# A hybrid encoder layer on 8 cores: bias and small loads on GpSimd's queue, part of h of pass 1 beside the softmax, mean squares of later passes from a token-major x

## The chip, the cores and the metric

The kernel runs as one program on the eight cores of one Trainium2 chip. The metric is the device time in microseconds of the slowest core, lower is better. Engines are called PE (TensorE), DVE (VectorE), ACT (ScalarE), POOL (GpSimd) and SP (SyncE).

## The reference, cut to what matters

```python
h = rmsnorm(x, norm_w)                       # x (T, 1024): x * rsqrt(mean(x*x) + eps) * norm_w
q, k, v, z_a, xbc, z_b, dt_raw, g_a, g_b = split(h @ w_in)
q = rmsnorm(q per head of 64); k = rmsnorm(k per head)
attn = softmax over a window of 128 keys (bias from rel_table, a sink per head) @ v
xbc = silu(causal_conv(xbc)); xs, bm, cm = split(xbc)
dt = softplus(dt_raw + dt_bias)
y, h_last = ssd_scan(xs, dt, -exp(a_log), bm, cm, h0)      # a state of 64 x 128 per head
y = gated rmsnorm((y + d_skip * xs) * silu(z_b))
x = x + (sigmoid(g_a) * (attn * silu(z_a)) @ w_o_attn + sigmoid(g_b) * y @ w_o_ssd) @ w_out
```

Each core writes y for 256 prompt tokens and 8 sample tokens. The scan's state depends on all earlier tokens, so each core also runs the x and B projections over the 1792 tokens ahead of its own.

## The kernel before, in words

Activations lie feature-major: 8 feature tiles (KT) of 128 partitions, tokens along the free axis. Every float32 product is made of two float32r parts, so a projection of a weight tile is 8 x 3 matmuls for each piece of columns (`project`, L1569, its matmuls at L1581 to L1583). A weight tile of 512 KB goes through four slots: SP loads it once the tile four places earlier has been projected (`load_w`, L481 to L488), ACT makes the high part (`high_w`, L669), DVE the low part (`low_w`, L1084), POOL that of five tiles (L587). `STREAM` is the order of the tiles: v, k, q (QK for short: two k, eight q), zb, then four passes over the earlier tokens, each with B (2), x (8), and in pass 1 also C (2), then za, ga, oa, gb, ob, out.

**h.** A pass has two column blocks of x (`PASS_BLOCKS`; 258 columns each in passes 1 and 3, 194 in 2 and 4), in two buffers that alternate. For each block: ACT squares x (`square`, L678), DVE sums the squares over the 8 feature tiles (`sum_squares`, L1096), PE averages over partitions (`mean`, L1606), ACT takes Ln and Exp (`root`, L693, L694), DVE refines by one Newton step of three instructions (`refine`, L1102 to L1104, called from `rstd`), DVE scales x in eight instructions (`scale`, L1119), ACT makes the high part (`high_h`, L684) and DVE the low part (`low_h`, L1128). Blocks of pass 1 are handled inside the QK loop (`FIRST_...` tables). Those of pass p+1 are handled inside pass p, at the step that the tables `NEXT_SQUARE`, `NEXT_MEAN`, `NEXT_ROOTS`, `NEXT_RSTD`, `NEXT_SCALE`, `NEXT_HIGH` and `NEXT_LOW` name (steps 0 to 11 are B, B, x0 to x7, C, C).

**QK loop.** At step i PE projects tile i and then averages the squares of tile i-1 (L1651). ACT squares tile i (L709), makes the high part of a weight tile three places on, then takes Ln and Exp of tile i-1 (L717, L718). DVE makes a low part of a weight, refines (L1102 to L1104) and scales (L1141, L1144; for k L1149) into q_n or k_n, which frees the PSUM bank that tile i+4 takes. After the loop DVE copies k_s (L1467).

**Softmax.** Five units of 64 queries. PE makes scores (L1666), DVE adds the bias and finds the maximum (`biased`, L1162 to L1170), ACT takes the exponentials (`exps`), DVE divides (`normalised`, L1178), PE transposes (L1676) and multiplies by v (L1687). Between them PE makes zb3 to zb7 and the three pieces of the dt projection of pass 1 (L1705, L1706), all of which share one PSUM bank, so each waits until ACT has copied the one before.

**The order of the queues.** Everything is written out by hand per engine. SP first loads x, constants and four weights, then w_dt, cached k and v, writes `rel_dram` (the bias rows, 64 times repeated; L516), issues two weight loads, waits for `rel_dram` (L521), reads the bias from it in eight DMAs (L526, L529), and goes on with the weights. In the passes each step of DVE's loop is: three conv taps (`taps`, L1253), `weigh_x` (L1267), dt tables of a pass (`dt_bias`, `dt_tables` in two stages from L1201 and from L1210 to L1219, `dt_decays`, `dt_weights`), `add_state`, `low_w`, then the work on h. Each of ACT's: copies from PSUM (L761), silu of the tile before (L787), the first tap (L775), dt exponentials, `high_w`, `keep_b` (L796), roots, `high_h`, `square`. PE's: `project`, `turn` of tile i-2 (L1749), `make_state` of i-3 (L1762), `cumulate` of the dt tables (L1726), `mean`, and the dt projection of the next pass behind the tile that `DT_BEHIND` names. POOL keeps conv tails in pass 1 (L580 to L582) and loads x of passes 3 and 4 (L595).

## Time and profile before

| what | us |
|---|---|
| median of 3 timed runs | 688.21 (687.9 to 700.51) |
| the profiled execution | 686.93 |
| its span, on core 3, the slowest | 685.4 |
| spans of the other cores | 674.9 to 682.8 |

The span goes from the first to the last instruction of the slowest core. The views used below read that core's trace: a stretch's row gives how long each engine was busy and the clock that TensorE was granted as a share of the full one (1.00 is 2.4 GHz, half of it 1.2 GHz); a row of waits gives who waited for whom; a row in order of time gives the start, the duration, the engine and line, and what was written from what.

### The profile page before, as it was taken

Reading aid. Unit: us, or ns where it says so; the run is one execution under the profiler, and the core shown is the slowest. Engines: PE = TensorE matmul, PEld = TensorE weight load, DVE = VectorE, ACT = ScalarE, POOL = GpSimd, SP = SyncE. Lnnn points to the kernel's source line nnn. Section 1 sums busy time; section 2 is a strip of 40 time slices with the busy share of each in tenths; the row PEclk is TensorE's granted clock in tenths of the full one; section 3 lists DMA queues with packets and bytes.
Section 4 is the critical chain, followed back from the end, with each engine's and each line's share of the span. In section 5 each row is a group of like instructions: output and inputs, shape, how many; then the busy total and the mean of one; then the engine's idle time right before and its main releaser. Section 6 shows DMA issues by size and latency. Waiting matters only on the chain.

```text
span 685.4 us, 13138 instructions; the slowest of 8 cores (674.9 to 685.4 us)
## 1 busy us (share of the span) xinstructions
PE 623.9 (91%) x4508; PEld 594.3 (87%) x4508; DVE 467.7 (68%) x813; ACT 355.2 (52%) x627; POOL 40.6 (6%) x66
## 2 busy tenths in 40 slices
PE   6979786999899999887898999999997989998897
PEld 5878776889899999887798999999996979998897
DVE  4756998621886764898928897677779783547654
ACT  4535453852855445576437563665476443274431
POOL 0000000321000001000010000200011110100000
PEclk9998898999999999998899999999999999899999
DMA  8784354112111113422242221842443433348452
GB/s 229 183 153 160 107 160 120 62 63 62 61 33 63 33 62 106 145 94 68 87 120 98 58 68 62 206 137 93 124 125 92 125 117 100 93 132 288 138 180 97
DMA packets 32096, 77.14 MB, mean 113 GB/s; under 512 B 3536, under 2 KB 16000, under 8 KB 32032
## 3 DMA queue, kind: packets, MB, share of 16 engines
q1 hardware_dynamic: 30368, 69.93, 33.9%
q0 software_dynamic: 1664, 6.39, 3.6%
q8 instruction: 37, 0.61, 0.4%
q14 instruction: 27, 0.22, 0.1%
HBM read 71.98 MB, written 4.05 MB: 111 GB/s over the span
## 4 chain that ended last, share of the span: by engine, by line
PE 50%; DVE 18%; issue 10%; DMA 10%; ACT 9%; SPq 1%; DVEq 1%; ACTq 0%; POOL 0%; POOLq 0%
PE banks L1581 13%; PE banks L1582 13%; PE banks L1583 13%; DMA w_lo_f<-w_tiles 6%; DVE shared L1253 4%; DVE w_lo L1084 3%; DMA rel_dram<-shared 2%; PE banks L1762 2%; ACT w_hi L669 2%; DMA ho_hi_f<-x_t 2%; DVE hp_f L1119 2%; PE banks L1749 1%; PE banks L1705 1%; PE banks L1706 1%; ACT shared L775 1%
## 5 line engine op out<-in xcount | busy, mean ns | idle before, releaser
L1581 PE MATMUL banks<-hp,w_hi 128*128 128x258 f32 (+2 forms) x544 | 169.1, 311 | 3.7 <-DVE hp_f L1403 2.0
L1084 DVE TENSOR_TENSOR w_lo<-w_lo_f,w_hi 128x1024 fp32r<-128x1024 f32 x105 | 129.2, 1232 | 59.9 <-ACT w_hi L669 58.7
L669 ACT ACTIVATE w_hi<-w_lo_f 128x1024 fp32r<-128x1024 f32 x110 | 115.5, 1051 | 96.7 <-DMA w_lo_f<-w_tiles 96.5
L1582 PE MATMUL banks<-hp,w_hi 128*128 128x258 f32 (+2 forms) x544 | 165.3, 304 | 0.0
L1583 PE MATMUL banks<-hp,w_lo 128*128 128x258 f32 (+2 forms) x544 | 165.1, 303 | 0.0
L1253 DVE SCALAR_TENSOR_TENSOR shared<-shared,params_sb 128x385 f32<-128x385 f32 (+3 forms) x126 | 95.9, 761 | 89.6 <-POOL shared L582 49.3
L1581 PE MATMUL banks<-ho_hi,w_hi 128*128 128x264 f32 (+3 forms) x432 | 135.3, 313 | 4.2 <-DVE shared L1149 1.3
L1582 PE MATMUL banks<-ho_lo,w_hi 128*128 128x264 f32 (+3 forms) x432 | 130.2, 301 | 0.0
L1583 PE MATMUL banks<-ho_hi,w_lo 128*128 128x264 f32 (+3 forms) x432 | 130.1, 301 | 0.0
L1581 PEld LDWEIGHTS banks<-hp,w_hi 128*128 128x128 f32 x544 | 105.1, 193 | 4.5 <-issue 4.3
L1582 PEld LDWEIGHTS banks<-hp,w_hi 128*128 128x128 f32 x544 | 104.9, 193 | 0.1
L1583 PEld LDWEIGHTS banks<-hp,w_lo 128*128 128x128 f32 x544 | 104.6, 192 | 0.0
L1581 PEld LDWEIGHTS banks<-ho_hi,w_hi 128*128 128x128 f32 x432 | 85.8, 199 | 8.7 <-issue 8.2
L1582 PEld LDWEIGHTS banks<-ho_lo,w_hi 128*128 128x128 f32 x432 | 85.9, 199 | 0.9 <-issue 0.5
L1583 PEld LDWEIGHTS banks<-ho_hi,w_lo 128*128 128x128 f32 x432 | 85.3, 197 | 0.0
L761 ACT ACTIVATE shared<-banks 128x258 f32<-128x258 f32 (+3 forms) x72 | 29.9, 418 | 73.7 <-PE banks L1583 73.4
L1581 PE MATMUL banks<-at_hi,w_hi 128*128 128x264 f32 x128 | 39.5, 309 | 2.9 <-DVE shared L1418 1.8
L775 ACT ACTIVATE shared<-shared,params_sb 128x385 f32<-128x385 f32 (+3 forms) x42 | 34.6, 824 | 8.4 <-ACT shared L761 7.4
L1582 PE MATMUL banks<-at_lo,w_hi 128*128 128x264 f32 x128 | 38.6, 301 | 0.0
L1583 PE MATMUL banks<-at_hi,w_lo 128*128 128x264 f32 x128 | 38.3, 300 | 0.0
L787 ACT ACTIVATE shared<-shared 128x512 f32<-128x512 f32 (+1 forms) x40 | 22.9, 573 | 23.5 <-DVE shared L1253 23.4
L1762 PE MATMUL banks<-shared 128*128 128x128 f32 x224 | 31.2, 280 | 1.3 <-DVE shared L1267 1.3
(224 smaller groups left out, 897.0 us busy)
## 6 DMA issues: line engine op xcount, KB each, us to landing
w_lo_f<-w_tiles SPq DMA_DIRECT2D x110, 512.0 KB, 3.6
hp_f<-x_t SPq DMA_DIRECT2D x2, 1032.0 KB, 12.8
hp_f<-x_t POOLq DMA_DIRECT2D x2, 1032.0 KB, 10.1
hp_f<-acs_dram POOLq DMA_DIRECT2D x2, 1024.0 KB, 13.1
hp_f<-x_t SPq DMA_DIRECT2D x2, 776.0 KB, 6.7
hp_f<-x_t POOLq DMA_DIRECT2D x2, 776.0 KB, 9.5
rel_dram<-shared SPq DMA_DIRECT2D x2, 656.0 KB, 11.6
shared<-x_t SPq DMA_DIRECT2D x1, 1056.0 KB, 9.9
```

The costliest lines, as they stand in the source:

```text
L669: act.activation(w_hi[:, i % SLOTS, :, :], w_raw[:, i % SLOTS, :, :], ACT.Copy).then_inc(S["w_hi_ready"], 1)
L761: act.activation(pre[:, slot, at:at + n], bank_of(s)[:, 0:n], ACT.Copy).then_inc(S["act_emptied"], 1)
L775: act.activation(acc[:, i % 3, H0:at], pre[:, slot, H0:at], ACT.Identity, bias=conv_wb[:, c, TAPS:TAPS + 1], scale=conv_wb[:, c, H0:TAPS]) ...
L787: last = act.activation(acc[:, i % 3, LEAD:PASS_COLS[p]], acc[:, i % 3, LEAD:PASS_COLS[p]], ACT.Silu)
L1084: dve.tensor_tensor(w_lo[:, i % SLOTS, :, :], w_raw[:, i % SLOTS, :, :], w_hi[:, i % SLOTS, :, :].bitcast(FP32), ALU.subtract).then_inc(S[ ...
L1119: last = dve.scalar_tensor_tensor(h[:, k, :], x[:, k, :], params[:, A_NORM + k:A_NORM + k + 1], mean_place(b)[1], ALU.mult, ALU.mult)
L1253: ins = dve.scalar_tensor_tensor(acc[:, i % 3, H0:n], pre[:, slot, j:n - H0 + j], conv_wb[:, c, j:j + 1], acc[:, i % 3, H0:n], ALU.mult, A ...
L1581: pe.matmul(out, w_hi[:, w, k, :], hi[:, k, :], start=k == 0, stop=False)
L1582: pe.matmul(out, w_hi[:, w, k, :], lo[:, k, :], start=False, stop=False)
L1583: mm = pe.matmul(out, w_lo[:, w, k, :], hi[:, k, :], start=False, stop=k == KT - 1)
L1705: pe.matmul(bank_of(s)[0:2 * NH, 0:n], w_dt[:, k, :], hi[:, k, :], start=k == 0, stop=False)
L1762: mm = pe.matmul(banks[:, 5 + i % 2, 0:P], b_tok[:, p % 2, m, g * P:(g + 1) * P], xw[:, i % 2, m, :], start=m == 0, stop=m == PASS_TILES[p ...
```

## The change

- **Queues.** w_dt, cached k and v, their copies to the outputs, the two `rel_dram` writes and the eight bias reads go from SP's queue to POOL's, after two blocks of x are squared. SP's weight loads follow one another.
- **QK.** ACT squares the Exp result into the buffer of squares (`qk_sq`), so that DVE refines in two instructions rather than three. The buffer stays in use until DVE has read it: ACT's square of tile i now waits for `qk_rstd_made` of tile i-2, rather than for PE's average of it. `high_w(AHEAD + 1)` comes after the first square.
- **h of pass 1.** `rstd` and `scale` of the second block and `low_h` of both leave the QK loop: `rstd` and half of `scale` stand ahead of the first softmax unit, the other half behind the second `biased`, both `low_h` in units 0 and 1. `high_h(second)` stands on ACT behind `exps(1)`. zb5 and zb6 come in units 0 and 1, the dt pieces in units 2 to 4.
- **Mean squares of passes 2 to 4.** ACT's squares of x and DVE's sums and refinements go. POOL loads ten tiles of 128 tokens x 1024 features (512 KB each, token-major) one after the other in pass 1, ACT squares each with an accumulated sum (`square_row`, steps 0 to 9), POOL makes -3 + mean times r squared from a power of -1/2 and spreads the result on a diagonal (`row_roots`, `spread_pass`), PE multiplies ones by it, and ACT copies the product from PSUM in place of Ln and Exp.
- **Order.** The work on pass 2's h comes three steps later in pass 1 (`NEXT_LATER`), and the dt projection of pass 2 behind C1 rather than behind x6; its tables, sums and weights follow two to three steps later.

```diff
@@ -137,7 +139,16 @@
-DT_BEHIND = {("x", KT - 2, _p - 1): _p for _p in range(2, PASSES + 1)} | {("zb", ZB_BEFORE + 1, 0): 1}
+TILE_OF = {p: PASS_START[p] // P for p in PASS_TILES}
+ROW_ORDER = ([TILE_OF[2] + m for m in range(PASS_TILES[2])] + [TILE_OF[2] - 1]
+             + [TILE_OF[3] + m for m in range(PASS_TILES[3] - 1)] + [TILE_OF[3] - 1]
+             + [TILE_OF[4] + m for m in range(PASS_TILES[4] - 1)])
+STAT_AT = {tile: i for i, tile in enumerate(ROW_ORDER)}
+DT_BEHIND = {("x", KT - 2, _p - 1): _p for _p in range(2, PASSES + 1)} | {("zb", ZB_BEFORE + 3, 0): 1}
+DT_BEHIND = {("C", 1, 1) if p == 2 else t: p for t, p in DT_BEHIND.items()}
@@ -465,15 +480,16 @@
-    NEXT_SQUARE, NEXT_MEAN, NEXT_HIGH, NEXT_LOW = {0: 0, 1: 1}, {2: 0, 3: 1}, {5: 0, 6: 1}, {6: 0, 7: 1}
-    FIRST_MEANS, FIRST_ROOTS, FIRST_HIGH = {0: 0, 1: 1}, {0: 0, 1: 1}, {4: 0, 7: 1}
-    FIRST_SCALE, FIRST_LOW = {1: 0, 4: 1}, {5: 0}
+    NEXT_MEAN, NEXT_HIGH, NEXT_LOW = {2: 0, 3: 1}, {5: 0, 6: 1}, {6: 0, 7: 1}
+    FIRST_MEANS, FIRST_ROOTS, FIRST_HIGH = {0: 0, 1: 1}, {0: 0, 1: 1}, {4: 0}
+    FIRST_SCALE = {1: 0}
-    NEXT_RSTD, NEXT_SCALE = {3: 0, 4: 1}, {3: (0, (0,)), 4: (0, (1,)), 5: (1, (0, 1))}
+    NEXT_LATER = {p: 3 if p == 1 else 0 for p in PASS_TILES}
+    NEXT_SCALE = {3: (0, (0,)), 4: (0, (1,)), 5: (1, (0, 1))}
-        p, j = t[2], PASS_STEP[t]
+        p, j = t[2], PASS_STEP[t] - NEXT_LATER[t[2]]
@@ -505,31 +521,7 @@
-            sp.dma_start(w_dt_raw[:, :, :].rearrange("p k n -> p (k n)"), w_dt_in).then_inc(M["w_dt_in"], 16)
-            sp.dma_start(k_s[:, :, 0:CHUNK], cached_k.rearrange("p (g n) -> p g n", g=NKV)).then_inc(M["cached_k_in"], 16)
-            sp.dma_start(v_win[0:CHUNK, UNITS - 1, :], cached_v).then_inc(M["cached_v_in"], 16)
-            sp.dma_start(k_kept, cached_k_rows).then_inc(M["kv_out"], 16)
-            sp.dma_start(v_kept, cached_v).then_inc(M["kv_out"], 16)
-            sp.wait_ge(S["rel_copied"], 1)
-            for h in range(2):
-                sp.dma_start(rel_dram[:, h * 32:(h + 1) * 32, :],
-                             rel_rows.unsqueeze(1).to_broadcast([NH, 32, RELS])).then_inc(M["rel_out"], 16)
-            load_w(SLOTS)
-            load_w(SLOTS + 1)
...
-            for i in range(SLOTS + 2, len(STREAM)):
+            for i in range(SLOTS, len(STREAM)):
@@ -605,13 +598,96 @@
+            def load_small():
+                pool.dma_start(w_dt_raw[:, :, :].rearrange("p k n -> p (k n)"), w_dt_in).then_inc(M["w_dt_in"], 16)
+                pool.dma_start(v_win[0:CHUNK, UNITS - 1, :], cached_v).then_inc(M["cached_v_in"], 16)
+                pool.dma_start(k_s[:, :, 0:CHUNK], cached_k.rearrange("p (g n) -> p g n", g=NKV)).then_inc(M["cached_k_in"], 16)
+                pool.dma_start(k_kept, cached_k_rows).then_inc(M["kept_out"], 16)
+                pool.dma_start(v_kept, cached_v).then_inc(M["kept_out"], 16)
+            def load_bias():
+                pool.wait_ge(S["rel_copied"], 1)
+                for h in range(2):
+                    pool.dma_start(rel_dram[:, h * 32:(h + 1) * 32, :],
+                                   rel_rows.unsqueeze(1).to_broadcast([NH, 32, RELS])).then_inc(M["rel_out"], 16)
+                pool.wait_ge(M["rel_out"], 32)
...
...
+            def load_row(i):
+                if i < len(ROW_ORDER):
+                    if i:
+                        pool.wait_ge(S["rows_squared"], i)
+                    pool.dma_start(row_tile[:, :], x_rows_in[ROW_ORDER[i] * P:(ROW_ORDER[i] + 1) * P, :])\
+                        .then_inc(M["rows_in"], 16)
+            def row_roots(i, n):
+                total, mean, r, t = (row_stats[:, j, i:i + n] for j in range(4))
+                pool.wait_ge(S["rows_squared"], i + n)
+                own(pool.tensor_scalar(mean, total, 1.0 / D, EPS, ALU.mult, ALU.add))
+                own(pool.tensor_tensor(r, mean, minus_half[:, 0:n], ALU.pow))
+                own(pool.tensor_tensor(t, r, r, ALU.mult))
+                own(pool.tensor_tensor(t, t, mean, ALU.mult))
+                own(pool.tensor_scalar(t, t, 1.0, -3.0, ALU.mult, ALU.add))
+            def spread_root(at, columns, tile):
+                i, n = STAT_AT[tile], columns.shape[1]
+                return pool.tensor_scalar(spread[:, at:at + n], columns, row_stats[:, 3, i:i + 1],
+                                          row_stats[:, 2, i:i + 1], ALU.mult, ALU.mult)
+            def spread_pass(p):
+                pool.wait_ge(S["mean_made"], PASS_BLOCKS[p][0])
+                if TILE_OF[p]:
+                    spread_root(0, ident[:, P - LEAD:P], TILE_OF[p] - 1)
+                else:
+                    pool.memset(spread[:, 0:LEAD], 0.0)
+                for m in range(PASS_TILES[p]):
+                    last = spread_root(LEAD + m * P, ident, TILE_OF[p] + m)
+                last.then_inc(S["spread_ready"], 1)
+            pool.wait_ge(S["squared"], 2)
+            load_small()
+            load_bias()
+            pool.wait_ge(M["consts_in"], 16)
+            load_row(0)
+                if t[2] == 1:
+                    load_row(PASS_STEP[t] + 1)
+                    if PASS_STEP[t] == ROW_GROUPS[0]:
+                        row_roots(0, ROW_GROUPS[0])
+                        spread_pass(2)
+                    if t == ("C", 1, 1):
+                        row_roots(*ROW_GROUPS)
+                if 1 < t[2] < PASSES and PASS_STEP[t] == 0:
+                    spread_pass(t[2] + 1)
@@ -668,13 +744,14 @@
+            def square_row(i):
+                act.wait_ge(M["rows_in"], 16 * (i + 1))
+                act.activation(row_tile[:, :], row_tile[:, :], ACT.Square, accum_out=row_stats[:, 0, i:i + 1])\
+                    .then_inc(S["rows_squared"], 1)
-                for p in range(3, PASSES + 1):
-                    if b in PASS_BLOCKS[p]:
-                        act.wait_ge(S["proj_done"], used_at[AT["x", KT - 1, p - 2]])
@@ -690,6 +767,9 @@
+                if b >= PASS_BLOCKS[2][0]:
+                    act.activation(out, psum, ACT.Copy).then_inc(S["rstd_made"], 1)
+                    return
@@ -705,7 +785,7 @@
-                    act.wait_ge(S["qk_mean_made"], i - 1)
+                    act.wait_ge(S["qk_rstd_made"], i - 1)
@@ -715,7 +795,8 @@
-                act.activation(out, out, ACT.Exp, scale=-0.5).then_inc(S["qk_root_made"], 1)
+                own(act.activation(out, out, ACT.Exp, scale=-0.5))
+                act.activation(qk_sq[:, i % 2, 0:n], out, ACT.Square).then_inc(S["qk_root_made"], 1)
@@ -955,9 +1036,10 @@
-            high_w(AHEAD + 1)
+                if i == 0:
+                    high_w(AHEAD + 1)
@@ -976,17 +1058,18 @@
+            high_h(second)
-                if u < len(PIECES["dt", 0, 1]):
-                    copy_dt(1, [u])
+                if u < 2:
+                    zb_copy(ZB_BEFORE + 2 + u)
+                    high_w(AT["zb", ZB_BEFORE + 2 + u, 0] + AHEAD)
-                    zb_copy(u + 2)
-                    high_w(AT["zb", u + 2, 0] + AHEAD)
+                    copy_dt(1, [u - 2])
@@ -1009,13 +1092,13 @@
-                if p < PASSES and j == NEXT_ROOTS:
+                if p < PASSES and j == NEXT_ROOTS + NEXT_LATER[p]:
-                if next_block(NEXT_SQUARE, t):
-                    square(next_block(NEXT_SQUARE, t))
+                if p == 1 and j < len(ROW_ORDER):
+                    square_row(j)
@@ -1113,7 +1196,9 @@
-                if b not in IN_PSUM:
+                if b >= PASS_BLOCKS[2][0]:
+                    dve.wait_ge(x_in[b], 16)
+                elif b not in IN_PSUM:
@@ -1130,7 +1215,9 @@
-                refine(qk_ms[:, i % 2, 0:n], banks[:, 6 + i % 2, 0:n], "qk_rstd_made")
+                r, t = qk_ms[:, i % 2, 0:n], qk_sq[:, i % 2, 0:n]
+                own(dve.scalar_tensor_tensor(t, banks[:, 6 + i % 2, 0:n], EPS, t, ALU.add, ALU.mult))
+                dve.scalar_tensor_tensor(r, t, -3.0, r, ALU.add, ALU.mult).then_inc(S["qk_rstd_made"], 1)
@@ -1460,20 +1547,22 @@
-                if i in FIRST_LOW:
-                    low_h(PASS_BLOCKS[1][FIRST_LOW[i]])
-            low_h(second)
+            rstd(second)
+            scale(second, range(KT // 2))
+            scale(second, range(KT // 2, KT))
+                if u < 2:
+                    low_h(PASS_BLOCKS[1][u])
@@ -1491,13 +1580,9 @@
-                if next_block(NEXT_SQUARE, t):
-                    sum_squares(next_block(NEXT_SQUARE, t))
-                if next_block(NEXT_RSTD, t):
-                    rstd(next_block(NEXT_RSTD, t))
-                if p < PASSES and j in NEXT_SCALE:
-                    block, halves = NEXT_SCALE[j]
+                if p < PASSES and j - NEXT_LATER[p] in NEXT_SCALE:
+                    block, halves = NEXT_SCALE[j - NEXT_LATER[p]]
@@ -1593,16 +1678,22 @@
-                pe.wait_ge(S["summed"], b + 1 - sum(other < b for other in IN_PSUM))
+                if b < PASS_BLOCKS[2][0]:
+                    pe.wait_ge(S["summed"], b + 1 - sum(other < b for other in IN_PSUM))
+                else:
+                    pe.wait_ge(S["spread_ready"], (b - PASS_BLOCKS[2][0]) // 2 + 1)
-                    pe.wait_ge(S["rstd_made"], b - 1)
+                    pe.wait_ge(S["rstd_made"], max(b - 1, PASS_BLOCKS[2][0] if b >= PASS_BLOCKS[2][0] else 0))
+                if b >= PASS_BLOCKS[2][0]:
+                    pe.matmul(mean_place(b)[0], ones, spread[:, c:c + n], start=True, stop=True).then_inc(S["mean_made"], 1)
+                    return
@@ -1889,10 +1980,10 @@
-                if u < len(PIECES["dt", 0, 1]):
-                    project_dt(1, [u])
+                if u < 2:
+                    project(("zb", ZB_BEFORE + 2 + u, 0))
-                    project(("zb", u + 2, 0))
+                    project_dt(1, [u - 2])
```

## Rows read from the trace of the kernel before

**Rows 1.** The page, busy time of each engine

```profile
PE 623.9 (91%) x4508; PEld 594.3 (87%) x4508; DVE 467.7 (68%) x813; ACT 355.2 (52%) x627; POOL 40.6 (6%) x66
```

**Rows 2.** Stretches of core 3: length, then busy time by engine, clock, DMA share

```profile
31.00:46.00 15.00, 15.00 (x103) 14.92 (x102) 8.73 (x6) 5.21 (x7) 0.00 (x0) 1.00 0.83 118
...
46.00:126.00 80.00, 62.19 (x408) 56.76 (x406) 62.79 (x108) 42.63 (x94) 3.29 (x2) 0.85 0.48 143
...
156.00:280.00 124.00, 121.61 (x922) 119.33 (x923) 78.47 (x122) 63.09 (x111) 10.22 (x39) 1.00 0.23 72
280.00:346.00 66.00, 54.24 (x290) 50.52 (x289) 56.89 (x94) 39.04 (x53) 0.00 (x0) 0.87 0.23 75
346.00:420.00 74.00, 70.98 (x567) 70.15 (x566) 57.22 (x103) 42.68 (x66) 1.75 (x2) 0.98 0.28 86
```

**Rows 3.** The waits of TensorE: total us, times, longest

```profile
PE banks L1749 <- ACT shared L787: 4.2, 1, 4.2
...
PE banks L1651 <- ACT shared L709: 3.9, 1, 3.9
...
PE banks L1726 <- DVE tables L1219: 4.7, 4, 1.5
```

**Rows 4.** SyncE's queue in order of time: start us, us, line

```profile
37.35 4.47 SPq L487 DMA_DIRECT2D w_lo_f<-w_tiles  x2
...
51.02 18.58 SPq L487 DMA_DIRECT2D w_lo_f<-w_tiles  x6
```

**Rows 5.** The chain that ended last, 28 to 60 us

```profile
30.96 14.66 DMA rel_dram<-shared
```

**Rows 6.** VectorE in order of time, QK stage

```profile
78.56 0.43 DVE L1102 TENSOR_TENSOR newton<-shared 128x264 f32<-128x264 f32 x1
...
80.19 0.48 DVE L1141 SCALAR_TENSOR_TENSOR shared<-banks,params_sb,shared 128x256 f32<-128x256 f32 x1
...
82.41 3.27 DVE L1119 SCALAR_TENSOR_TENSOR hp_f<-hp_f,params_sb,mean_sq 128x258 f32<-128x258 f32 x8 [0.18 <-DVE mean_sq L1104]
...
103.19 0.28 DVE L1467 COPY shared<-shared 128x256 f32<-128x256 f32 x1
```

**Rows 7.** TensorE in order of time, QK stage

```profile
79.70 0.61 PE L1651 MATMUL banks<-shared,consts_sb 128*128 128x264 f32 x2
...
83.05 0.60 PE L1651 MATMUL banks<-shared,consts_sb 128*128 128x264 f32 x2
```

**Rows 8.** ScalarE in order of time, QK stage, first and last of four instructions

```profile
80.01 0.39 ACT L709 ACTIVATE shared<-banks 128x264 f32<-128x264 f32 x1 [4.02 <-PE banks L1583]
...
81.82 0.43 ACT L718 ACTIVATE shared<-shared 128x264 f32<-128x264 f32 x1
```

**Rows 9.** VectorE in order of time, around the first softmax unit

```profile
108.55 2.30 DVE L1128 TENSOR_TENSOR hp<-hp_f,hp 128x2064 fp32r<-128x2064 f32 x1
110.77 1.22 DVE L1162 TENSOR_TENSOR shared<-banks,shared 128x1024 f32<-128x1024 f32 x1
```

**Rows 10.** Groups of VectorE, each shape apart

```profile
L1096 DVE TENSOR_REDUCE column_sums<-hp_f 128x258 f32<-128x2064 f32 x4 | 15.5, 3913 | 0.0
...
L1096 DVE TENSOR_REDUCE column_sums<-hp_f 128x194 f32<-128x1552 f32 x4 | 11.9, 2982 | 0.0
```

**Rows 11.** VectorE in order of time, pass 2

```profile
274.87 0.18 DVE L1201 TENSOR_SCALAR tables<-tables 128x48 f32<-128x48 f32 x1
...
281.76 0.83 DVE L1210 SCALAR_TENSOR_TENSOR tables<-tables 128x48 f32<-128x48 f32 x3
...
337.03 2.30 DVE L1128 TENSOR_TENSOR hp<-hp_f,hp 128x2064 fp32r<-128x2064 f32 x1
```

**Rows 12.** DMA issues: count, KB each, us from issue to landing

```profile
w_lo_f<-w_tiles SPq DMA_DIRECT2D x110, 512.0 KB, 3.6
...
hp_f<-x_t POOLq DMA_DIRECT2D x2, 1032.0 KB, 10.1
...
hp_f<-state_in POOLq DMA_DIRECT2D x1, 512.0 KB, 18.2
```

More of the change, by code:

```diff
@@ L82 @@
 C_EPS = C_FIRST + 1
-NCONST = C_EPS + 1
+C_HALF = C_EPS + 1
+ROW_GROUPS = (4, 6)
+NCONST = C_HALF + max(ROW_GROUPS)
 A_NORM, A_QW, A_KW, A_CONV = 0, KT, KT + 1, KT + 2
@@ L137 @@
 BLOCK_COLS = COLS_A // 2
-DT_BEHIND = {("x", KT - 2, _p - 1): _p for _p in range(2, PASSES + 1)} | {("zb", ZB_BEFORE + 1, 0): 1}
+TILE_OF = {p: PASS_START[p] // P for p in PASS_TILES}
+ROW_ORDER = ([TILE_OF[2] + m for m in range(PASS_TILES[2])] + [TILE_OF[2] - 1]
+             + [TILE_OF[3] + m for m in range(PASS_TILES[3] - 1)] + [TILE_OF[3] - 1]
+             + [TILE_OF[4] + m for m in range(PASS_TILES[4] - 1)])
+assert len(ROW_ORDER) == sum(ROW_GROUPS) == TILE_OF[1]
+STAT_AT = {tile: i for i, tile in enumerate(ROW_ORDER)}
+DT_BEHIND = {("x", KT - 2, _p - 1): _p for _p in range(2, PASSES + 1)} | {("zb", ZB_BEFORE + 3, 0): 1}
+DT_BEHIND = {("C", 1, 1) if p == 2 else t: p for t, p in DT_BEHIND.items()}
 def segments():
@@ L389, in build_program @@
     names = ("w_hi_ready w_lo_dve w_lo_pool proj_done act_emptied dve_emptied "
-             "fill_ready warmed squared summed mean_made root_made rstd_made scaled h_hi_ready h_ready "
+             "fill_ready warmed rows_squared spread_ready pool_own squared summed mean_made root_made rstd_made scaled h_hi_ready h_ready "
              "qk_squared qk_mean_made qk_root_made qk_rstd_made k_s_ready "
@@ new lines, in load_bias @@
+            def load_bias():
[4 more added lines that the diff above has]
+                pool.wait_ge(M["rel_out"], 32)
+                for h in range(2):
+                    for par in range(2):
+                        head = (2 * h + par) * CHUNK * RELS
+                        blocks = slice(par * NKV, (par + 1) * NKV)
+                        pool.dma_start(bias[h * CHUNK:(h + 1) * CHUNK, blocks, :],
+                                       bass.AP(rel_dram.tensor, head + CHUNK - 1,
+                                               [[RELS - 1, CHUNK], [4 * CHUNK * RELS, NKV], [1, P]])).then_inc(M["bias_in"], 16)
+                        pool.dma_start(bias_s[h * MINE:(h + 1) * MINE, blocks, :],
+                                       bass.AP(rel_dram.tensor, head + NREL + MINE - 1,
+                                               [[RELS - 1, MINE], [4 * CHUNK * RELS, NKV], [1, P]])).then_inc(M["bias_in"], 16)
@@ new lines, in _, with own @@
+            chain = [0]
+            def own(ins):
+                chain[0] += 1
+                ins.then_inc(S["pool_own"], 1)
+                pool.wait_ge(S["pool_own"], chain[0])
+            def load_row(i):
[4 more added lines that the diff above has]
+                        .then_inc(M["rows_in"], 16)
@@ L1994, in constants @@
     out[:, C_EPS] = EPS
+    out[:, C_HALF:C_HALF + max(ROW_GROUPS)] = -0.5
     out[:, C_FIRST] = NEG if core == 0 else 0.0
```

26 lines of the change are left out of this document (10 added, 16 removed).

## The prediction

> **What bounds the kernel now.** I read the page first: TensorE is busy 623.9 us, 91% of the span, VectorE 68%, ScalarE 52% [rows 1]. So work taken from the other engines counts only where TensorE waits for them. The table of stretches shows where that is. In pass 1 (156 to 280) TensorE is full, 121.6 of 124 us at full clock, VectorE 78.5: nothing taken from VectorE there can show. Between 46 and 126 (QK and the start of the softmax) TensorE has 62.2 of 80 us at a granted clock of 0.85, VectorE 62.8. In pass 2 (280 to 346) it has 54.2 of 66 at 0.87, and VectorE 56.9, nearly all. In pass 3 it has 71.0 of 74 [rows 2]. Of the waits of TensorE, one of 3.9 us is for the first square of QK, one of 4.2 in pass 2 is for a silu that stood behind VectorE's sums, and four of at most 1.5 are for the dt tables, 4.7 together [rows 3]. The change touches these three stretches. I then read each in order of time.
>
> **QK, the start.** The weight tile of q2 is issued at 51.02, because SP waits for the write of rel_dram, which ran 14.7 us from 30.96, and then issues eight bias reads [rows 4, 5]. It landed 4.7 us later, near 55.7, and ScalarE and VectorE, whose queues have it ahead of the first roots, went on from there. In the changed kernel it is issued when the first k tile is projected, an estimated 4 us after the loads at 37.35, near 41.5. Ends for its landing: 45.1 with the 3.6 us of a weight load [rows 12], and 55.7 as now. The DMA engines are 83% busy with rel_dram from 31 to 46 [rows 2], two other tiles are ahead, and rel_dram slows too, as it shares; I take 48.5. The chain of roots starts 7.4 us earlier (ends 0 and 10.6).
>
> The Trainium skill, page "DMA: Bandwidth & Descriptors", section "Issuing engines are not separate DMA queues", says that transfers started by different engines run on the same 16 DMA engines and interleave, and that another issuer saves only issue time. By that rule alone the sum would keep the interleaving, which helps a small transfer behind a long one, and lose the rest; what it would do here as a case of its own is rival B.
>
> **QK, the loop.** Now VectorE sets the pace. Its refinement takes three instructions, from 78.56 to the scale at 80.19, 0.54 each, and a q tile with its weight subtraction 3.28 us [rows 6]. TensorE could do one in 3.35 (79.70 to 83.05) [rows 7], hardly more. One instruction goes, 0.54 x 8, and a second block of x goes (refine 1.6, scale 3.3) [rows 6], and a low part of 2.3 [rows 9]. If only VectorE mattered this would be 11.4 us. But the change adds a wait: ScalarE's square of tile i waits for VectorE's refinement of i-2, and behind it in ScalarE's queue stand the high part of a weight and the root of i-1, which VectorE's next refinement needs. That is a ring. Its length: from the start of the square to the end of Exp 2.24 us (80.01 to 82.25) [rows 8], the new square as the other one 0.39, with a gap 0.1, two hand-overs of 0.1, two instructions of VectorE 0.97: 3.9 us per tile, more than either engine needs. From the end of the first block the eight q tiles then take 2.7 (nothing to wait for), 4.0, 4.5 (ScalarE also makes a high part of h), four times 3.9, and 1.9 for the last (no square ahead of it): 28.7 us. Now it is 7 x 3.28 + 2.25 + 4.9 + 2.2 = 32.3 up to 103.19 [rows 6, 9]. Gain 3.6 (ends: 1.5, if a ring costs 4.2; 7.5, if it goes at TensorE's 3.35). With 7.4 and 0.2 from the k tiles, k_s is copied 11.2 us earlier, near 92.
>
> **Softmax.** Ahead of the first bias addition (110.77) stands a low part of 2.3 [rows 9]; then there stand a refinement and half a scale, 1.6 + 1.6. The weight parts ahead of it follow TensorE's zb tiles and come 11.7 us earlier, so the bias addition comes 10.8 earlier. The other half of the scale (1.6) is hidden by zb4 on TensorE, with about 1.5 us to spare; without that cover it costs 1.6. ScalarE's high part of the second block comes ahead of its copy of zb4, and zb5 waits for that copy, as all share one bank. VectorE's low part of the same block takes 2.3 [rows 9]; I take 1.9 for ScalarE, and nothing hides it; another 0.4 goes where ScalarE's exponentials crowd behind it. Pass 1 starts 8.5 us earlier. The bias itself is needed only near 100; its ten DMAs on POOL, at issue to landing of 10.1 [rows 12], are in by 70, and cost nothing.
>
> **Pass 1.** VectorE loses sums and refinements, ScalarE two squares, and TensorE is full [rows 2]. Ten squares of rows (an estimated 1.3 us each) come to ScalarE, whose load is 63 of 124 us. POOL makes nine small instructions at 0.6 us (its mean on the page) [rows 1], 5.5 us, within a step of some 10, and each is waited for one step later. I take 0 (ends -1 and +1).
>
> **Pass 2.** Out go two sums of 3.9 [rows 10] and two refinements of 1.6: 11.0 us of VectorE. In come the dt tables of this pass, which now lie beside the C tiles of pass 1: 3.1 us from 274.87 and 2.4 from 281.76 [rows 11], and ScalarE's exponentials with two table loads between. The dt projection behind C1 also waits for VectorE's last low part, some 1.9 us. So B0 ends 2.2 us later than now. From there VectorE is chained to ScalarE (taps, bias, exp, tables, taps, tables), about 14.5 us to the last table, while TensorE has work for 10.3: it waits 4.2 for `cumulate` rather than at most 1.5 [rows 3], and I give the tile behind it 1.6 more for a lower clock. Step by step on VectorE: B0 is done at 293.2, B1 298.8, x0 304.1, x1 312.3 (half a scale with it), x2 318.2, x3 325.2 (a whole scale), x4 331.2, x5 337.2 (a low part each). Now x5 is done at 339.3 with the low part from 337.03, which releases the dt projection of pass 3 [rows 11]. That is 2.1; I take 2.5, as ScalarE has two table loads less. Ends: 0 if the table chain takes all, 11 if all that is removed shows.
>
> **Pass 3.** The first sum of 3.0 [rows 10] stands ahead of the taps of B1, and two waits follow from there, for `weigh_x` and of 1.5 for the tables [rows 3]. TensorE is idle 3.0 us in the whole stretch, and its clock of 0.98 costs up to 1.5 [rows 2]. The 3.0 go, and I take 1.0 of the clock. Gain 4.0 (ends 2.5 and 6.0, both sums).
>
> **The sum.** 8.5 + 0 + 2.5 + 4.0 = 15.0 us. The profiled execution took 686.93, span 685.4 and 1.5 around it; so 671.9. The median of the runs is 1.3 above the profiled execution: 673.2, and I forecast 673. A measurement of this kernel can tell about 2% from no change, that is below 674.4 or above 702.
>
> **Rivals.**
> A. VectorE's removed work shows in full. For it: VectorE is busy 56.9 of 66 us in pass 2, and TensorE has 11.8 us idle there [rows 2]. Against it: the chain through ScalarE above. QK then gains 4 more, and pass 2 another 8: 661.
> B. The transfers are no earlier. The DMA engines are the limit (0.83 busy [rows 2]), the write of rel_dram takes all they have whoever issues it, and q2 lands near 55 as now. For it: the two loads at 37.35 [rows 4] stood behind it. Against it: from 46 on nothing holds the engines, and the tile is issued 9.5 us sooner. It takes 7.4 away: 680.6. [...]
> C. Slower: the row loads. Each is issued by POOL only after ScalarE has squared the one before, and ScalarE waits for it in every step, ahead of its copies from PSUM. A step of pass 1 has 124 / 12 = 10.3 us; landing, square and hand-overs need L + 2.2. It decides from L = 8.1. With L = 10.1, as of the 1032 KB loads [rows 12], nine steps lose 2.0 each, 18 in all, and the kernel is at 691; with 18.2, as the last load behind others, 9 x 10.1 = 91 and some 764. Against it: a weight of the same 512 KB lands in 3.6 [rows 12], and the queue is empty there.
> D. It does not do what it says: the ring of QK costs what the shorter refinement gives, 4.2 rather than 3.9 per tile and worse behind the blocks; then QK gives the start alone: 676.
>
> **How the numbers follow.** Forecast 0.53 (alone 667 to 679), A 0.20, B 0.14, C 0.05, D 0.08. The range 659 to 684 leaves out C's worse half and the joined bounds of A. Faster by over 2%: A and rather more than half of the forecast, 0.55; within 2%: 0.40; slower 0.05.
>
> **What would show it.** Right: the weight load of q2 issued near 41.5 and landed before 50; q tiles of VectorE spaced 3.9 with idle time before L1103's successor, for ScalarE; k_s near 92; pass 1 starting near 147.6; a wait of about 4 for the dt tables in pass 2 and TensorE waiting for the last low part still; no wait for tables of over 1 in pass 3; ScalarE not waiting for rows. Wrong: q tiles at 3.4 or less, a pass 2 shorter by more than 6, or row loads landing after 8 us.

## The result, and the profile after

The changed kernel is 1.2% faster: the ratio of its time to that of the kernel before is 0.988, 95% interval 0.9833 to 0.9928; its profiled execution took 679.68 us, the runs of the kernel before that belong beside it 687.9 and 688.21. A second set of runs gave 0.9908 (0.9875 to 0.9942). That is 6 to 8 us, where 15 were forecast. The direction held, the size did not. (In some executions the cores of one die show a lower clock and the time is some per cent longer; ratios are of the others alone, of which e9_all below has only one, so that it has no ratio.)

The page's first line and the stretches of core 6, which ended last. The columns of a stretch are its length, busy time of TensorE, its weight loads, VectorE, ScalarE and GpSimd, the granted clock, the share of the DMA engines and GB/s:

```profile
PE 615.8 (91%) x4508; PEld 588.2 (87%) x4508; DVE 439.4 (65%) x779; ACT 355.5 (52%) x643; POOL 69.5 (10%) x114
```

```profile
31.00:46.00 15.00, 15.00 (x111) 14.94 (x110) 11.39 (x8) 7.91 (x12) 1.31 (x2) 1.00 0.71 73
46.00:126.00 80.00, 61.21 (x409) 57.60 (x408) 56.05 (x96) 44.29 (x100) 7.15 (x9) 0.87 0.51 153
159.00:284.00 125.00, 119.92 (x909) 117.44 (x910) 71.92 (x110) 67.60 (x125) 26.86 (x67) 1.00 0.35 114
284.00:350.00 66.00, 56.13 (x315) 52.92 (x314) 45.92 (x90) 35.08 (x51) 0.83 (x2) 0.90 0.24 73
350.00:425.00 75.00, 75.00 (x617) 73.72 (x616) 53.90 (x101) 41.07 (x64) 3.85 (x6) 1.00 0.29 92
```

Beside [rows 1, 2]: VectorE lost 28 us of work, 6.7 of them in QK and 11 in pass 2. TensorE has no idle time left in pass 3 (75.0 of 75). But between 46 and 126 it is as badly fed as before: 61.2 us of 80 now, 62.2 then. The waits of TensorE (total us, times, longest):

```profile
PE banks L1666 <- DVE w_lo L1167: 7.8, 4, 4.4
...
PE banks L1817 <- DVE tables L1306: 6.2, 3, 4.2
PE banks L1757 <- DVE shared L1249: 5.3, 1, 5.3
...
PE banks L1742 <- ACT shared L789: 4.6, 4, 3.3
PE banks L1796 <- DVE hp L1213: 4.2, 2, 2.5
PE banks L1666 <- ACT at_hi_f L916: 2.8, 2, 2.2
```

The first is the key. Its longest, 4.4 us, is q0 waiting for the low part of its weights, and the chain of work that ended last goes through it:

```profile
40.15 11.68 DMA w_lo_f<-w_tiles
51.97 1.06 ACT w_hi L745
53.13 1.24 DVE w_lo L1167
```

The wait is new in name only. Before the change ScalarE's queue had the high part of q0's weights ahead of the first square, so the 3.9 us that TensorE waited for that square [rows 3] were a wait for the same load. In ScalarE's order of time, before:

```profile
48.49 1.06 ACT L669 ACTIVATE w_hi<-w_lo_f 128x1024 fp32r<-128x1024 f32 x1 [10.75 <-DMA w_lo_f<-w_tiles]
49.58 0.50 ACT L709 ACTIVATE shared<-banks 128x392 f32<-128x392 f32 x1
```

A load of 512 KB that lands in 3.7 us elsewhere took 11.68. The queue of GpSimd and the DMA issues (count, KB each, us from issue to landing) say what stood beside it:

```profile
33.91 1.31 POOL L613 DMA_DIRECT2D rel_dram<-shared  x2 [12.37 <-ACT shared L1028]
49.95 0.64 POOL L620 DMA_DIRECT2D shared<-rel_dram  x1 [14.72 <-DMA rel_dram<-shared]
```

```profile
w_lo_f<-w_tiles SPq DMA_DIRECT2D x110, 512.0 KB, 3.7
row_tile<-x_rows POOLq DMA_DIRECT2D x10, 512.0 KB, 3.8
hp_f<-x_t SPq DMA_DIRECT2D x2, 1032.0 KB, 13.2
```

The write of rel_dram ran until 49.4 (14.72 us of waiting on GpSimd, 14.66 on SyncE before [rows 5]), and no weights landed before it had ended, however early they were issued. They did not even share the DMA engines with it. This is core 6 from 40.5 to 48, with three weight loads of SyncE issued (at 40.15, 40.59 and 45.00) and none landed; SyncE's queue (q1, hardware_dynamic) has no row, and GpSimd's (q0) has all the packets. Its row gives packets, MB and the share of the 16 engines' time:

```profile
DMA packets 158, 0.75 MB, mean 99 GB/s; under 512 B 16, under 2 KB 16, under 8 KB 158
q0 software_dynamic: 158, 0.75, 97.1%
```

The other cores read the same within their write. The rows x_rows land in 3.8 us, as fast as weights.

Two executions can't be laid over each other by the clock: the cores of one kernel differ by up to 3.5 us in their opening already. So I took, on each core, the time of the last matmul of a tile from the trace, and the medians over eight cores of the differences. This table serves for all that follows (us; x7.2 is the last x tile of pass 2, and "to end" goes from x7 of pass 4 to the last matmul):

```
                   k1-q1  q1-q3  q3-q7 q7-zb2 zb2-zb4 zb4-zb7 zb7-x7.2 pass 3 pass 4  to end
before              14.1    8.6   23.1   12.1    18.8    31.6    194.8   78.4   56.4   189.1
changed             14.1    6.7   19.9   12.1    19.9    34.4    193.0   73.2   56.6   191.5
f1_changed          13.9    6.7   19.9   12.1    20.3    34.4    193.7   73.2   56.6   194.2
e3_sp_queue         13.0    9.6   20.3   12.1    20.2    34.4    193.8   73.2   56.6   191.3
e2_copies16          7.6    7.0   20.3   12.1    21.7    34.4    194.1   73.2   56.6   191.3
e6_rel_late          7.6    6.7   25.6   11.2    21.5    34.4    194.2   73.2   56.6   189.8
e1_no_ring          13.9    6.7   18.1    9.6    24.9    34.4    194.3   73.2   56.6   192.3
e8_x_late           14.4    6.7   18.0    9.6    20.3    34.4    194.9   73.2   56.6   191.9
e10_ring_x_late     13.8    6.7   19.8   11.9    17.7    35.9    193.8   73.2   56.6   195.2
e5_zb_first         14.1    6.7   19.8   12.1    21.4    33.8    194.6   73.2   56.6   191.4
e7_dt_first         14.2    6.7   19.8   12.1    22.4    34.4    190.4   73.2   56.6   189.9
e4_sums_back        13.8    6.7   20.0   11.9    21.6    34.4    195.7   79.4   56.4   193.9
f2_all               7.6    6.7   18.5    9.6    19.2    33.8    190.4   73.2   56.6   194.0
```

From k1 to x7 of pass 4 the kernel went from 439.0 us to 429.7 (431.2 in f1_changed). The medians of the larger parts: from k1 to zb2 57.8 before, 52.8 after; from zb2 to zb7 50.3 before, 54.2 and 55.4 after; passes 1 and 2 together 1.8 or 1.1 less; pass 3 5.2 less. The last 190 us, which the change does not touch, differ by core and by execution (below) and blur the whole by some us.

### The profile page after: what moved, and what is told of

Its sections match the earlier page's. It is cut to its first block, busy times and chain, and to the rows that moved or that the text cites. A ratio compares the mean times of both kernels' runs of the same rounds, so it can differ in the third digit from the quotient of the medians.

```text
span 677.4 us, 13146 instructions; the slowest of 8 cores (664.0 to 677.4 us)
## 1 busy us (share of the span) xinstructions
PE 615.8 (91%) x4508; PEld 588.2 (87%) x4508; DVE 439.4 (65%) x779; ACT 355.5 (52%) x643; POOL 69.5 (10%) x114
## 3 DMA queue, kind: packets, MB, share of 16 engines
q1 hardware_dynamic: 27248, 67.60, 31.6%
## 4 chain that ended last, share of the span: by engine, by line
PE 58%; DVE 15%; ACT 10%; issue 9%; DMA 6%; DVEq 1%; POOL 0%; ACTq 0%; SPq 0%; POOLq 0%
PE banks L1666 15%; PE banks L1667 14%; PE banks L1668 14%; DMA w_lo_f<-w_tiles 5%; DVE shared L1340 3%; ACT w_hi L745 2%; DVE w_lo L1167 2%; PE banks L1853 2%; PE banks L1840 1%; DVE hp_f L1204 1%; PE banks L1796 1%; DMA ho_hi_f<-x_t 1%; PE banks L1797 1%; ACT shared L856 1%; PE banks L1943 1%
## 5 line engine op out<-in xcount | busy, mean ns | idle before, releaser
L1666 PE MATMUL banks<-hp,w_hi 128*128 128x258 f32 (+2 forms) x544 | 167.2, 307 | 2.8 <-DVE w_lo L1167 2.4
L1667 PE MATMUL banks<-hp,w_hi 128*128 128x258 f32 (+2 forms) x544 | 163.7, 301 | 0.0
L1666 PEld LDWEIGHTS banks<-hp,w_hi 128*128 128x128 f32 x544 | 103.3, 190 | 3.7 <-issue 3.4
L1667 PEld LDWEIGHTS banks<-hp,w_hi 128*128 128x128 f32 x544 | 103.2, 190 | 0.1
L1668 PEld LDWEIGHTS banks<-hp,w_lo 128*128 128x128 f32 x544 | 103.0, 189 | 0.0
## 6 DMA issues: line engine op xcount, KB each, us to landing
hp_f<-x_t POOLq DMA_DIRECT2D x2, 1032.0 KB, 11.7
```

Of the source, the lines that this page charges most:

```text
L1666: pe.matmul(out, w_hi[:, w, k, :], hi[:, k, :], start=k == 0, stop=False)
L1667: pe.matmul(out, w_hi[:, w, k, :], lo[:, k, :], start=False, stop=False)
L1668: mm = pe.matmul(out, w_lo[:, w, k, :], hi[:, k, :], start=False, stop=k == KT - 1)
```

## The experiments

Ratios are to the kernel before, with their 95% intervals. What separates the theories is mostly the table.

**The queue undone.** The changed kernel with bias and small loads back on SyncE, in the order and with the waits of the kernel before.

```
-            pool.wait_ge(S["squared"], 2)
-            load_small()
-            load_bias()
...
+            sp.wait_ge(S["rel_copied"], 1)
...
-            for i in range(SLOTS, len(STREAM)):
+            for i in range(SLOTS + 2, len(STREAM)):
```

> The changed kernel with only the queue undone: bias and small loads on SyncE's queue, as in the kernel before. Theory 1 (the move to POOL's queue brings only what SyncE spent on issuing eight reads, since the write of rel_dram holds the engines): q2's weights land 2 to 3 us later, q0 and q1 as in the changed kernel, the end of q3 is 0 to 2 us later, and the whole 0 to 2 slower. The recorded prediction gave the move 7.4. Rival (the move costs something, as POOL's issues and SyncE's now interleave and q3's weights land among the reads): the whole equal or faster than the changed kernel.

Ratio 0.9925 (0.9893 to 0.9958). From k1 to zb2 it takes 54.9 us instead of 52.8: the queue is worth 2.1 us. (It brings 2.9 between q1 and q3 and costs 1.1 ahead of q1.) The chain of work of its slowest core shows both halves of the story, the write that no weight load gets past and the eight reads that SyncE then issued (48.74 to 53.98) before q2:

```profile
34.03 14.64 DMA rel_dram<-shared
48.68 0.02 issue
...
54.07 5.02 DMA w_lo_f<-w_tiles
```

**A quarter of the write.** rel_dram with 16 copies of the table; the skewed read then goes in groups of 16 partitions.

```
-    rel_dram = dram("rel_dram", [NH, CHUNK, RELS], "Internal")
+    COPIES = 16
+    rel_dram = dram("rel_dram", [NH, COPIES, RELS], "Internal")
...
+                        for at in range(0, CHUNK, COPIES):
+                            pool.dma_start(bias[h * CHUNK + at:h * CHUNK + at + COPIES, blocks, :],
+                                           bass.AP(rel_dram.tensor, head + CHUNK - 1 - at,
+                                                   [[RELS - 1, COPIES], [4 * COPIES * RELS, NKV], [1, P]]))\
```

> The changed kernel, but rel_dram holds 16 copies of the table instead of 64, so that its write is a quarter of the bytes, and the bias is read by 20 DMAs of 16 partitions instead of 8. Theory 1 (the weights of q0 and q1 are issued at 40 but land at 52 and 53, since the write of rel_dram has the DMA engines until 49.4, whoever issues it): the write takes about 4 us instead of 15, q0's weights land near 44, TensorE's wait of 4.4 for the low part of q0 goes, and QK starts 4 to 7 us earlier; the kernel gains 4 to 7. Rival (VectorE's two sums of squares of 3.9 each until 45, or ScalarE's queue, would hold q0's low part back as much): the weights land near 44 and q0 is not more than 1 us earlier. Second rival (the twenty small reads cost POOL and the engines what is saved): q2 and q3 no earlier.

Ratio 0.9804 (0.9775 to 0.9833). Its DMA issues:

```profile
w_lo_f<-w_tiles SPq DMA_DIRECT2D x110, 512.0 KB, 3.6
...
rel_dram<-shared POOLq DMA_DIRECT2D x1, 328.0 KB, 5.0
```

q0's weights landed 3.8 to 5.6 us after their issue (11.7 to 12.0 in the changed kernel), the wait for q0 is gone, and q1 ends 6.5 us earlier (7.6 for 14.1). So VectorE's sums, the rival, did not hold it. From k1 to zb2 it takes 47.1 us for 52.8, and of these 5.7 us 3.7 to 5.2 are left at x7 of pass 4, as zb2 to zb4 is longer. This is the start that the forecast had put at 7.4, and it comes with fewer bytes in the write; the queue alone did not bring it. Whether 16 copies on SyncE's queue would do as well was not run.

**The same write later**, behind the landing of q3's weights.

```
                 pool.wait_ge(S["rel_copied"], 1)
+                pool.wait_ge(w_in[3], 32)
```

> The changed kernel, with the write of rel_dram (all 64 copies) held back until the weights of q3 have landed. Theory 1 (it is the bytes of this write that hold whatever shares the DMA engines with it, wherever it stands): the weights of q0 to q3 land within 5 us of their issue and q1 ends 6 us earlier, as with 16 copies; but the weights of q4 to q6 are issued beside the write and land 8 to 11 us after their issue, more than the three tiles of 3.35 us that are loaded ahead, so TensorE waits there and q7 ends 2 to 5 us later than with 16 copies. Rival (the write was only in the way of the start): q7 as early as with 16 copies.

Ratio 0.9876 (0.9826 to 0.9926). The start is as short as with 16 copies, and the price comes back: q3 to q7 takes 25.6 us for 20.3. The chain of its slowest core has one weight load of

```profile
61.67 15.19 DMA w_lo_f<-w_tiles
```

Theory 1 held in both halves; only the delay of the loads beside the write was longer than its 8 to 11 us. Beside 16 copies, the write cost 5.7 us up to q7 at the start and 4.8 here (k1 to q7: 35.0, 40.7 and 39.8).

**No ring.** The square of the root goes to a buffer of its own, so ScalarE's square of tile i waits for the mean of i-2 again.

```
+    qk_r2 = words(at + 4 * HO, 2, HO)
...
-                    act.wait_ge(S["qk_rstd_made"], i - 1)
+                    act.wait_ge(S["qk_mean_made"], i - 1)
```

> The changed kernel, but ScalarE writes the square of the first root into a buffer of its own (words behind qk_ms that nothing else uses in this stage), so that its square of tile i waits for TensorE's mean of i-2 again, as before the change, and not for VectorE's refinement of i-2. Theory 1 (the ring that the prediction named is what spaces the q tiles by 3.9 us, and it also holds TensorE while VectorE scales the first block of x): q tiles go at TensorE's pace of 3.35, the wait of 4.5 us between the projections of q3 and q4 shrinks by 2 or more, and from the end of q1 to the end of q7 it takes 23 us instead of 26.6; the whole kernel gains about 3. Rival (the pace is set by TensorE or by VectorE's own work, and the ring has slack): from q1 to q7 still 26 to 27, and the whole unchanged.

Ratio 0.9887 (0.9857 to 0.9917): nothing on the whole. In the changed kernel the ring is plain. ScalarE's square and TensorE's mean (3.3 us) wait while VectorE scales the block of x, and after it VectorE's weight parts stand 3.9 us apart:

```profile
73.29 0.39 ACT L789 ACTIVATE shared<-banks 128x264 f32<-128x264 f32 x1 [5.65 <-DVE shared L1220]
```

```profile
87.01 1.23 DVE L1167 TENSOR_TENSOR w_lo<-w_lo_f,w_hi 128x1024 fp32r<-128x1024 f32 x1 [0.80 <-ACT w_hi L745]
...
90.94 1.23 DVE L1167 TENSOR_TENSOR w_lo<-w_lo_f,w_hi 128x1024 fp32r<-128x1024 f32 x1 [0.80 <-ACT w_hi L745]
```

Without it k1 to zb2 takes 48.7 us, 4.1 less: 1.8 of them between q1 and q7, where theory 1 had 3.6, and the rest behind q7. Then zb2 to zb4 takes 24.9 for 19.9, and pass 1 starts no earlier. Neither theory had this. The chain of its slowest core names it, the weights of zb5 and behind them the first bias addition:

```profile
94.91 11.17 DMA w_lo_f<-w_tiles
...
111.88 1.15 DVE shared L1250
```

SyncE issued a 1032 KB load of x for pass 2 (behind zb4's weights) just ahead of them. VectorE's queue has zb5's low part ahead of the bias addition, so that one waited 9.2 us in all.

**No ring, and x for pass 2 later.**

```
-                for b, t in zip(PASS_BLOCKS[2], (("zb", 4, 0), ("zb", 6, 0))):
+                for b, t in zip(PASS_BLOCKS[2], (("x", 0, 1), ("x", 2, 1))):
```

> The run without the ring, and besides the two loads of x for pass 2 (1032 KB each) are issued behind the weight loads of x0 and x2 of pass 1 instead of behind those of zb4 and zb6: the scale of pass 2 needs them only in the second half of pass 1, since the mean squares no longer come from them. Theory 1 (without the ring QK ended 3.9 us earlier, but the first bias addition waited for the weights of zb5, which lay behind a 1032 KB load of x in the same queue and landed at 99.9, 6 us after their issue): they land 3.6 us after their issue, the first bias addition is 3 to 4 us earlier than in the changed kernel, zb4 ends 20 us after zb2 instead of 25, pass 1 starts 3 to 4 us earlier than in the changed kernel, and the whole gains 3 to 4 over it. Rival (the softmax starts late for another reason, such as the copies to both halves of k or the bias): zb4 ends 24 or 25 us after zb2 as without the ring alone.

Ratio 0.9775 (0.9707 to 0.9843). The same place in the chain, on its slowest core:

```profile
95.13 3.75 DMA w_lo_f<-w_tiles
...
104.67 1.15 DVE shared L1250
```

zb2 to zb4 is back at 20.3; k1 to zb7 takes 103.6 us for 107.0 to 108.2, and theory 1 held. The next run says how much of this is the load's.

**x for pass 2 later, ring kept.** The same edit of the load alone.

> The changed kernel with one edit: the two loads of x for pass 2 behind the weight loads of x0 and x2 of pass 1. Theory 1 (in the changed kernel, too, they hold the weights of zb4 and zb5 back, by an amount that differs between executions): the weights of zb5 land 3.6 us after their issue on every core, zb4 ends 19 to 20 us after zb2, and the whole is 0 to 2 us below the changed kernel. Rival (with the ring the weights of zb5 have time enough): no difference in this stretch.

Ratio 0.99 (0.9864 to 0.9937), not to be told from the changed kernel. zb5's weights landed 3.5 to 4.2 us after their issue on all cores, against 4.6 to 5.8 in the changed kernel's first profile and 5.1 to 8.1 in its second. k1 to zb7 is 106.1, that is 0.9 to 2.1 less, and beside 103.6 it leaves 2.5 us to the ring. zb2 to zb4 fell to 17.7, more than theory 1 had, but zb4 to zb7 rose to 35.9 and took 1.5 of it back. So alone the ring's removal brings nothing, the later load 0.9 to 2.1, both together 3.4 to 4.6.

**zb4's copy first.**

```
-            high_h(second)
             zb_copy(ZB_BEFORE + 1)
             high_w(AT["zb", ZB_BEFORE + 1, 0] + AHEAD)
+            high_h(second)
```

> The changed kernel with one order changed: ScalarE copies zb4 and makes the high part of the weight behind it before it makes the high part of the second block of h, not after. Theory 1 (zb5 waits 2.2 us for the copy of zb4 because 1.9 us of high part stand ahead of it, as the prediction had it): this wait goes, and pass 1 starts 1.5 to 2.2 us earlier. Rival (the 1.9 us only move: copy_turned and the exponentials behind it come as late, and attend waits instead): pass 1 starts within 0.5 of the changed kernel.

Ratio 0.9855 (0.9789 to 0.992). TensorE's waits, which were 2.8 (longest 2.2) and 1.3 (longest 0.7):

```profile
PE banks L1767 <- DVE shared L1265: 2.0, 2, 1.3
...
PE banks L1666 <- ACT at_hi_f L916: 1.0, 2, 0.6
```

zb4 to zb7 falls by 0.6 only, 33.8 for 34.4. The rival was nearly right: the wait goes, and the softmax's next one takes most of it.

**The bias of dt first in pass 2.**

```
                 p, j = t[2], PASS_STEP[t]
+                if DT_FROM.get(i) == 2:
+                    dt_bias(2)
                 taps(t)
```

> The changed kernel with one order changed: in pass 2 VectorE adds the bias of dt ahead of the taps of B0, not behind them, so that ScalarE's exponentials and the tables start while VectorE would wait for B0. Theory 1 (TensorE's wait of 4.2 us for the tables of pass 2 is the chain from the dt projection through VectorE and ScalarE, as the prediction had it): the tables are ready about 2.3 us earlier, the wait falls to about 2, and pass 2 is 2 us shorter. Rival (the chain is held by ScalarE's copies and table loads, or something else is late behind the tables): pass 2 unchanged within 0.5.

Ratio 0.9787 (0.9688 to 0.9885). The wait for the tables and TensorE's clock in the pass:

```profile
PE banks L1819 <- DVE tables L1306: 4.0, 3, 1.9
```

```profile
284.00:350.00 66.00, 58.45 (x333) 55.34 (x332) 47.11 (x92) 36.14 (x54) 3.31 (x6) 0.92 0.24 73
```

The longest wait fell from 4.2 to 1.9, and zb7 to x7.2 by 2.6 to 3.3: the wait, and some clock given back (0.92 for 0.90).

**The mean squares undone**, with squares, sums and refinements of passes 2 to 4 as before, and pass 2's dt projection behind x6.

```
-    NEXT_LATER = {p: 3 if p == 1 else 0 for p in PASS_TILES}
+    NEXT_LATER = {p: 0 for p in PASS_TILES}
...
-                if p == 1 and j < len(ROW_ORDER):
-                    square_row(j)
+                if next_block(NEXT_SQUARE, t):
+                    square(next_block(NEXT_SQUARE, t))
...
+                if next_block(NEXT_SQUARE, t):
+                    sum_squares(next_block(NEXT_SQUARE, t))
```

> The changed kernel with only the mean squares of passes 2 to 4 undone: ScalarE's squares and VectorE's sums and refinements of the blocks as before, no row loads, the dt projection of pass 2 behind x6 of pass 1 as before. Theory 1 (the mean squares are nearly all of what the change brought: 1.4 us in passes 1 and 2 together and 5.2 in pass 3): from the end of zb7 to the end of x7 of pass 2 some 195 us instead of 193.6, pass 3 78.4 instead of 73.2, and the whole 6.6 slower, that is about the time of the kernel before. Rival (part of it comes from passes that start at another clock, not from the work removed): pass 3 within 2 us of the changed kernel's.

Ratio 1.0009 (0.9977 to 1.004): the time of the kernel before. Two of its waits in the passes:

```profile
PE banks L1823 <- DVE shared L1340: 8.6, 7, 3.1
PE banks L1680 <- DVE column_sums L1167: 5.9, 3, 3.9
```

zb7 to x7.2 takes 195.7 (2.0 to 2.7 more) and pass 3 79.4 (6.2 more). So the mean squares, with the order of pass 1 that was changed for them and is undone here too, are worth 8 to 9 us. That is all that the change brought on the whole: ahead of the passes this run keeps the rest of the change, gains 5.5 us up to zb2 (52.3 for 57.8) and loses about as much from there to zb7.

**Five edits together**: 16 copies, no ring, x later, zb4's copy first, the bias of dt first.

> The changed kernel with five edits together: 16 copies in rel_dram, no ring, the loads of x for pass 2 later, zb4 copied before the high part of the second block, and the bias of dt ahead of the taps of B0 in pass 2. If the parts add up: 5.2 (16 copies, measured) and 3 to 4 (ring with late x) and 1.5 to 2 and 2, that is 11 to 13 us below the changed kernel, near 669. Rival (they share the same slack in the softmax, where zb5 to zb7 are bound by the exponentials): 6 to 8 below it.

One execution of 660.56 us, with 416.2 us from k1 to x7 of pass 4. It ran again beside the changed kernel.

> The five edits together once more, beside the changed kernel on the same chip. Theory 1 (the parts add up, as one execution of 660.6 had it): 2 to 3% below the changed kernel, a ratio to the kernel before near 0.96. Rival (that execution was a lucky one of its cores' offsets): a ratio of 0.97 or more.

Ratio 0.9662 (0.9607 to 0.9717), against 0.9908 for the changed kernel beside it: 2.5% faster than that. From k1 to x7 of pass 4 it takes 415.4 us for 431.2, 15.8 less, more than the 11 to 13 expected of the parts. A piece of the difference can be seen: with 16 copies alone zb5's weights landed 5.1 to 9.3 us after their issue and zb2 to zb4 took 21.7, so part of that gain was eaten by the load of x; here they landed after 3.4 to 4.5 and it takes 19.2. The rest of the surplus has no run of its own.

> The changed kernel itself once more, beside the combination. Its ratio to the kernel before should be 0.988 again (0.983 to 0.993), and its profile tells how far a stage differs between two executions of one kernel: from k1 to zb2 52.8 us, pass 3 73.2, both within 0.5; from zb2 to zb4 19.9 in the first execution, but 21 to 25 in other kernels with the same code there, so here anything from 19.9 to 23.

That run gave the second ratio above, and in the table no section of it up to x7 of pass 4 is more than 0.7 from the first profile.

## Why the prediction was wrong

The step that failed is **"QK, the start"**: it let q2's weights share the DMA engines with the write of rel_dram. It put their landing at 48.5 with "ends 45.1 and 55.7", and took 7.4 us (by its own numbers 7.2). On core 6 they were issued at 45.00, when k0 was done, as foreseen, but landed at 54.64, 9.6 us later; q0's, issued at 40.15, landed at 51.83. On core 3, where q0's load is issued at 37.27 as before the change, k_s is copied at 96.6: "near 92" was foreseen, and before it was 103.2. The queue was worth 2.1 us (e3_sp_queue), and in place of a share the trace shows that nothing of SyncE's queue moved while the write of the other queue ran.

The error was in the reading of [rows 2, 5]: I had 83% busy DMA engines and a write of 14.66 us in hand, and still let the small load win a share of them. Two rows hinted at it. The 3.9 us before the first square were a wait for q0's load behind the write, and that load, issued at 37.35, took 11.0 us. But it stood in the write's own queue then, so it could not tell whether another queue would get past.

The miss of 5.3 us was rival B, to which I gave 0.14. B's 680.6 also comes near the measured time, in part by luck: it has nothing gained at the start, where 2.1 us were, and the softmax as forecast, where 1.2 to 2.4 more were lost. The Trainium skill, "DMA: Bandwidth & Descriptors", section "Issuing engines are not separate DMA queues", has another issuer save only the time of issuing; the trace agrees, with 2.1 us gained, within the 5.24 that SyncE had spent on the eight reads. That this rule would do here what rival B says, as the prediction has it, is too strong: the rule leaves that time of issuing, and B leaves nothing. The same section has transfers of different issuers interleave. Here the rows from 40.5 to 48 show otherwise, no packet of SyncE's beside 158 of GpSimd's, and the measurement decides.

The other steps:

- **QK, the loop**: right. VectorE's eight q tiles after the block were forecast at 28.7 us with steps of 3.9; the trace has 29.1 (71.17 to 100.24) with steps of 3.92, and the table gives 2.9 us gained beside the queue, for 3.6. What it did not see is that the ring also holds TensorE during the block (a wait of 3.3 us), and its price: 4.1 us in QK, of which 2.5 reach pass 1 once x comes later.
- **Softmax**: mis-sized. Forecast 2.7 us lost, measured 3.9 and 5.1. (The 11.7 us by which the prediction has the weight parts earlier come from no row; its own QK gives 11.2.) The term for ScalarE's high part was found as the 2.2 us wait, but e5_zb_first shows that removing it returns 0.6. The other part is a transfer that I took as hidden: "The bias itself" was in time, but the load of x for pass 2 holds back zb5's weights by 1 to 4.5 us against the 3.6 of a load by itself. It was there before the change too, and it takes back what is won ahead of it. Why zb4 to zb7 takes 34.4 and not 31.6, when removing the 2.2 us wait gives 0.6, was not tried further; the second block's scale and low parts, which now stand among the softmax's instructions, are what is left, and that is not shown.
- **Pass 1 and 2**: forecast 2.5, measured 1.8 and 1.1 (2.0 to 2.7 by e4_sums_back). The wait for `cumulate` is 4.19 us, forecast 4.2, and TensorE still waits for the last low part, 2.5.
- **Pass 3**: forecast 4.0, measured 5.2 (6.2 by e4_sums_back), inside its ends. No wait is left there.
- **Rival A** (VectorE's removed work shows in full) asked for pass 2 shorter by 11; it was not. **Rival C** is out: rows land in 3.8 us, well under the 8.1 from which it would decide, and ScalarE waited for one of them once, 0.4 us. **Rival D** had the ring cost all that the shorter refinement gives; steps stayed at 3.92 and the loop gained 2.9, so it is out, though without the ring QK would have gained 4.1 more (e1_no_ring).

Step by step, 5.3 of the missing 7 to 9 us are the start, 0.7 the loop, 1.2 to 2.4 the softmax; the passes about even out.

## What to carry to other kernels

When a DMA is to be issued earlier, look for what has the DMA engines at that time and read when the transfers already issued beside it land; here an earlier issue behind a busy write, even from another queue, was worth 2.1 us, less than the issue time. Shrink such a write, or check what stands under it: a quarter of the bytes was worth 5.7 us from k1 to zb2, where a queue of its own was worth 2.1. And a gain ahead of a stage with a late transfer shows nothing until that transfer moves: the ring's removal alone brought 0 and x later alone 1 to 2, both together 3.4 to 4.6, so try such pairs together before dropping either.

## What the runs showed of the hardware

- The write of rel_dram moves 2 x 656 KB in 14.7 us, 91 GB/s, from an SBUF source of 16 partitions. In the trace it went as 1024 packets of 1312 bytes from SyncE's queue and 256 of 5248 bytes from GpSimd's, in the same time. While it runs it takes 97% of the engines' time at 99 GB/s (core 6, 40.5 to 48), and no packet of SyncE's weight loads moves, though they are in another queue. Other transfers do run side by side: from 54 to 58 on core 6, 28.9% of the engines' time goes to SyncE's queue (weights) and 62.9% to GpSimd's (mostly the bias reads). What limits the write, and why it lets nothing past, was not tried.
- The last 190 us, the same code in all these kernels, took from 183 to 202 us on single cores. Core by core this goes with the granted clock: the time at 1.2 GHz in this section was 3.4 us on the shortest and 24 to 31 on the longest. Two cores of the changed kernel's profiled execution show it over the whole run too:

```profile
core 5: 664.0 us, clock 0.974
core 6: 677.4 us, clock 0.960
```

A gain of a few us in one stage is better read from that stage on eight cores than from the time of the slowest one.
